# Product-key experts: the whole table streamed and multiplied with all tokens, in place of gathered rows

## The chip, the core and the metric

The kernel runs on one core of a Trainium2 chip. The metric is the device time of one execution in microseconds (us). The engines are named as in the profile: PE is the matrix engine (PEld its weight loads), DVE the vector engine, ACT the scalar engine, POOL the general engine, SP the engine that issues most transfers.

## What is computed

A layer of two blocks on 256 tokens of 1024 floats, all in 32-bit floats. The part that the change touches is the second half of the first block: each token picks 16 rows in each of 8 heads out of a table of 128 x 128 = 16384 rows, and each row has a vector u (1024) and a vector v (1024).

```
q = (hb @ w_q).reshape(PEER_TOKEN_BLOCK, PEER_HEADS, 2, PEER_HALF)
s = jnp.einsum('thpc,hpkc->thpk', q, sub_keys)
top_s, top_i = lax.top_k(s, PEER_TOPK)
cand_s = top_s[:, :, 0, :, None] + top_s[:, :, 1, None, :]
cand_i = top_i[:, :, 0, :, None] * N_KEYS + top_i[:, :, 1, None, :]
fin_s, fin_pos = lax.top_k(cand_s.reshape(...), PEER_TOPK)
idx = jnp.take_along_axis(cand_i.reshape(...), fin_pos, axis=-1)
gates = jax.nn.softmax(fin_s, axis=-1)
act = jax.nn.gelu(jnp.einsum('thkd,td->thk', expert_u[idx], hb), approximate=False)
out = jnp.einsum('thk,thkd->td', gates * act, expert_v[idx])
```

The second block follows: a projection, attention over 8 heads and a recurrent mixer side by side, an output projection, and a mixture of 32 experts of which each token takes 4 (402.7 MB of expert weights, streamed).

## The kernel before

Tokens are two tiles of 128. Weights come in chunks of 1 MB (128 partitions x 2048 floats) through a ring of 12 slots; SP issues them in the order `LOADS`, and a chunk waits until the slot's last user has counted up `chunk_done`. The first block's input projection (`z`, L1785) takes a chunk with 16 products of 128x128 weights and 256 token columns. Then follow the branches (L1853), the output projection per token tile (`mixed_out`, L1868), the queries (`query_block`, L1890) and the scores against the keys (L1906, L1921).

The rows are gathered: for each of 256 picks (`PICKS`: 2 token tiles x 128 picks a token), POOL issues an indirect transfer (L752) that brings, for each of the 128 tokens of the tile, its own row of u and v (8 KB a token, 1 MB a pick) into one of 7 ring slots (`G_SLOTS`). DVE multiplies the u half with the token's vector and sums (`dot`, L1332), ACT makes the weight and a diagonal matrix (`weight`, L876 to L885), and PE multiplies the v half with that diagonal matrix and accumulates (`weighted`, L1933); its end counts up `v_done`, for which POOL waits before it reuses the slot.

The order of the other work is written by hand around the picks. Query blocks, the picking of rows (`selection`, in 15 pieces a group) and, from pick 132 on, all of the second block's work on token tile 0 (generators `attention(0)`, `mixer(0)`, `output(0)`, released by the table `first_slots` through `up_to`) stand between the picks on every engine. Tile 1 of the second block runs after the last pick (`to_end`), since its recurrent state comes from tile 0. Then the 32 experts run (`expert`, L2354, L2385), whose weights arrive in pairs of chunks; the first pairs wait for ring slots and arena that tile 1 sets free.

Of the kernel before, what the change touches and what calls it, by code (L numbers as in the profile page):

```python
# [14 lines left out]
P = 128  # L15
D = 1024
# [47 lines left out]
OUT_BANK = (4, 6)  # L64
# [10 lines left out]
N_PROJ = N_MB + N_RW  # L75
LAST = RW % CW
# [14 lines left out]
def stream_order():  # L91
# [21 lines left out]
C_MB = C_KEYS + 1  # L113
# [28 lines left out]

GROUPS = ((0, 0, 1), (0, 1, 1)) + tuple((tt, h, PAIR) for tt in range(TT) for h in range(0, HEADS, PAIR))[1:]
GROUP_AT = {tt * HK + h * TOPK: g for g, (tt, h, n) in enumerate(GROUPS)}
IDX_AT = {0: 1, TOPK // 2: 2, **{c: g + 2 for c, g in GROUP_AT.items() if c}}
SELECT_AT, PIECES, EXP_PIECE = 9, 15, 9

FIRST_HALF = 11
PIECES_BY = [min(2 * c + 2, PIECES) + max(0, c + 1 - SELECT_AT) for c in range(PICKS)]
# [3 lines left out]

UNITS = ((0, 0), (1, 0), (0, 1), (2, 0), (1, 1), (3, 0), (2, 1), (3, 1))
UNIT = {mt: u for u, mt in enumerate(UNITS)}
BLOCKS_AT = {1: (0, 1, 2, 3), 2: (7, 8, 9, 10), 3: (16, 17, 18, 19), 4: (20, 21, 22, 23), 5: (27, 28, 31, 33),
             6: (38, 40, 42, 44), 7: (48, 50, 52, 54)}
EVAC_LAG = 2
BLOCK_OF = {c: (u, i) for u, at in BLOCKS_AT.items() for i, c in enumerate(at)}
KEPT_AT = {at[3] + 1: u for u, at in BLOCKS_AT.items()}  # L160
SCORED_AT = {at[3] + EVAC_LAG: u for u, at in BLOCKS_AT.items()}
SCORES_KEPT_AT = {at[3] + EVAC_LAG + 1: u for u, at in BLOCKS_AT.items()}

SECOND_AT, TURN_AT = 4, 5

ACT_LAG, PE_LAG = 1, 2


def first_slots():
    at = {"sum": 0, "norm": 1, "gain": 2, "norm1": 3, "xn": 4, "xres": 5, "turn": 6, "msq": 20, "msum": 21, "rms": 22, "qk": 23, "mscore0": 24, "soft": 26,
          "exp": 27, "prob0": 28, "prob1": 28, "mturn0": 30, "mturn1": 31, "att": 33,
          "mixl": 23, "loin": 24, "lora": 26, "sigw": 27, "scan": 29, "mixk": 29, "ksum": 31, "kn": 31, "exps": 32, "mixr": 32,
          "kmod": 33, "rkk": 34, "bonus": 35, "gup": 36, "mixv": 36, "kk": 37, "tilde": 38, "bon": 39, "tok": 40,
          "gram0": 42, "gram1": 43, "nt": 44, "aff": 40, "z1": 64, "wu": 65, "phi0": 71, "phi1": 72, "q2": 78, "yp": 79,
          "ys": 82, "ln1": 88, "ln2": 90, "ln3": 91, "tn0": 99, "tn1": 100, "norm2": 100, "route": 104, "wr": 8, "more": 8}
    for j in range(2 * N_MB):
        at["mb%d.%d" % (j // 2, j % 2)] = 7 + j
# [45 lines left out]
def slot_of(n):  # L225
    if n < C_Q:
        return n % SLOTS
# [2286 lines left out]
```

## Time and profile before

| | |
|---|---|
| runs | 1986.1, 1986.5, 1990.58 us, median 1986.5 |
| profiled execution, span | 1988.1 us (its own time: the page gives the span alone) |
| PE busy | 1732.8 us, 87% |
| DVE busy | 929.6 us, 47% |
| ACT busy | 472.8 us, 24% |
| POOL busy | 289.9 us, 15% |
| moved by transfers | 772.97 MB, mean 389 GB/s |

The busy shares are averages over four stages that differ: projections to about 199 us, the gather to 908 us, tile 1 of the second block to 1072 us, the experts to the end. In the trace each product of 32-bit floats stands as two records, with a weight load each: a `z` chunk has 16 products in the code and 32 records in the trace. A PE row's duration is that of the records one after another, with their latency; the pace is read from start to start.

### The profile page before, as it was taken

The page shows a single profiled execution, that of the slowest core. Times are in us where ns is not written, and L with a number is a line of the kernel's source. Part 1 is how long each engine was busy: PE and PEld are TensorE (multiplying, and loading weights), DVE is VectorE, ACT ScalarE, POOL GpSimd, SP SyncE. Part 2 cuts the span into 40 slices and gives each one's busy share as a digit, 9 for nine tenths or more (in the row PEclk, how much of TensorE's full clock was granted, in tenths as well). Part 3 has the DMA queues.
Part 4 walks back from the last instruction along what each step waited for, and adds up shares of the span by engine and source line. Part 5 has one row for each costly group of instructions (what it writes and reads, how often), then busy time and mean ns, then how long its engine had stood idle before and what let it go on. Part 6 is the DMA issues. An engine that isn't in the chain of part 4 may idle for free.

```text
span 1988.1 us, 29696 instructions
## 1 busy us (share of the span) xinstructions
PE 1732.8 (87%) x12010; PEld 819.9 (41%) x12010; DVE 929.6 (47%) x1998; ACT 472.8 (24%) x1183; POOL 289.9 (15%) x286
## 2 busy tenths in 40 slices
PE   7999977666679877868979999999999999999997
PEld 6888644211135533415764333333333333333332
DVE  4754878788664765654423223222323232323222
ACT  1111434333344633343211011101111011101101
POOL 1000334333433344440000000000000000000000
PEclk9999999767679989978878999999999999999999
DMA  9991999999999999999518999999999999999997
GB/s 387 377 381 70 383 420 418 421 421 421 420 398 420 393 413 420 419 417 384 200 45 355 427 426 427 429 427 427 428 428 427 428 428 428 429 427 427 428 428 298
DMA packets 81849, 772.97 MB, mean 389 GB/s; under 512 B 9076, under 2 KB 9332, under 8 KB 10200
## 3 DMA queue, kind: packets, MB, share of 16 engines
q1 hardware_dynamic: 44192, 500.50, 60.0%
q0 software_dynamic: 36864, 268.45, 32.9%
q10 hardware_dynamic: 696, 2.66, 0.4%
q8 instruction: 69, 1.13, 0.2%
q14 instruction: 28, 0.23, 0.0%
HBM read 770.53 MB, written 1.05 MB: 388 GB/s over the span
## 4 chain that ended last, share of the span: by engine, by line
PE 58%; DMA 23%; DVE 9%; ACT 5%; issue 3%; POOL 1%; ACTq 0%; DVEq 0%; POOLq 0%; SPq 0%
PE psum L2354 18%; DMA ring<-in_expert_uv,arena 15%; PE psum L2385 10%; PE psum L1785 6%; PE psum L1933 5%; DMA ring<-in_w_gate_up 4%; PE psum L2397 3%; PE psum L2056 2%; DMA gates_mats<-in_w_gate_up 2%; DMA arena<-in_w_gate_up 2%; DVE ring L1332 2%; PE psum L1890 2%; PE psum L1976 2%; PE psum L1868 1%; PE psum L1853 1%
## 5 line engine op out<-in xcount | busy, mean ns | idle before, releaser
L1933 PE MATMUL psum<-ring,arena 64*64 64x512 f32 x2048 | 343.2, 756 | 157.4 <-ACT arena L885 152.8
L1332 DVE CUSTOM_DVE_ANT_0 ring<-ring,arena 128x1024 f32<-128x1024 f32 x256 | 312.5, 1225 | 177.3 <-DMA ring<-in_expert_uv,arena 168.5
L752 POOL DMA_INDIRECT ring<-in_expert_uv,arena x256 | 278.7, 1089 | 599.7 <-PE psum L1933 394.9
L2354 PE MATMUL psum<-ring,arena 128*64 128x512 f32 x1248 | 275.1, 594 | 4.1 <-DMA ring<-in_w_gate_up 3.4
L1933 PEld LDWEIGHTS psum<-ring,arena 64*64 64x64 f32 x2048 | 65.3, 153 | 356.8 <-ACT arena L885 327.9
L1730 DVE TENSOR_SCALAR arena<-psum 128x512 f32<-128x512 f32 x32 | 22.1, 692 | 374.3 <-PE psum L2354 374.3
L1045 ACT ACTIVATE arena<-arena 128x512 f32<-128x512 f32 x32 | 20.2, 630 | 732.7 <-DVE arena L1730 732.7
L2354 PEld LDWEIGHTS psum<-ring,arena 128*64 128x64 f32 x1248 | 87.5, 137 | 187.3 <-issue 177.2
L2385 PE MATMUL psum<-ring,arena 128*64 128x512 f32 x608 | 134.7, 595 | 0.7
L2354 PE MATMUL psum<-arena 128*64 128x512 f32 x592 | 132.1, 594 | 0.9 <-DMA arena<-in_w_gate_up 0.9
L876 ACT ACTIVATE arena<-arena 128x1 f32<-128x1 f32 x256 | 51.7, 202 | 318.7 <-DVE arena L1332 316.1
L1785 PE MATMUL psum<-arena,ring 128*128 128x256 f32 x512 | 112.4, 381 | 0.0
L1739 DVE TENSOR_TENSOR arena<-psum,arena 128x512 f32<-128x512 f32 x32 | 22.1, 692 | 188.9 <-PE psum L2385 188.9
L1785 PEld LDWEIGHTS psum<-arena,ring 128*128 128x128 f32 x512 | 97.5, 191 | 13.5 <-issue 0.4
L1742 DVE TENSOR_TENSOR xres<-xres,psum 128x1024 f32<-128x1024 f32 x64 | 75.3, 1218 | 40.8 <-PE psum L2397 40.8
L885 ACT ACTIVATE arena<-ident,arena 128x64 f32<-128x64 f32 x256 | 89.0, 348 | 8.4
L2397 PE MATMUL psum<-arena 64*128 64x512 f32 x256 | 63.6, 611 | 26.8 <-issue 26.8
L2354 PEld LDWEIGHTS psum<-arena 128*64 128x64 f32 x592 | 41.3, 137 | 88.0 <-issue 84.7
L880 ACT ACTIVATE arena<-arena,peer_g 128x1 f32<-128x1 f32 x256 | 75.4, 295 | 8.9
L2385 PEld LDWEIGHTS psum<-ring,arena 128*64 128x64 f32 x608 | 42.9, 137 | 80.0 <-issue 78.5
L1890 PEld LDWEIGHTS psum<-arena,ring 128*128 128x128 f32 x512 | 61.7, 198 | 25.4 <-issue 25.4
L2385 PE MATMUL psum<-arena 128*64 128x512 f32 x320 | 71.5, 596 | 0.0
(362 smaller groups left out, 1898.5 us busy)
## 6 DMA issues: line engine op xcount, KB each, us to landing
ring<-in_w_gate_up SPq DMA_DIRECT2D x78, 2048.0 KB, 29.1
ring<-in_stream SPq DMA_DIRECT2D x91, 1024.0 KB, 13.2
ring<-in_w_down SPq DMA_DIRECT2D x38, 2048.0 KB, 29.4
arena<-in_w_gate_up SPq DMA_DIRECT2D x37, 2048.0 KB, 28.7
arena<-in_w_down SPq DMA_DIRECT2D x20, 2048.0 KB, 28.1
gates_mats<-in_w_gate_up SPq DMA_DIRECT2D x13, 2048.0 KB
gates_mats<-in_w_down SPq DMA_DIRECT2D x6, 2048.0 KB
ring<-in_expert_uv,arena POOLq DMA_INDIRECT x256
```

Source lines behind the costliest of these rows:

```text
L752: pool.indirect_dma_start(ring[:, G_SLOTS[b], :], None, expert_uv, bass.IndirectOffsetOnAxis(peer_i[:, tt, k:k + 1], 0)).then_inc(row_in[b ...
L876: act.activation(one, one, ACT.Gelu).then_inc(weight_step, 1)
L880: act.activation(peer_w[:, 0, c % 4:c % 4 + 1], one, ACT.Copy, scale=peer_g[:, tt, k:k + 1]).then_inc(weight_step, 1)
L885: act.activation(diag[:, c % 4, :], ident2[:], ACT.Copy, scale=peer_w[:, 0, c % 4:c % 4 + 1]).then_inc(diag_ready, 1)
L1332: dve.tensor_tensor_reduce(u, u, h2[tt], 1.0, 0.0, ALU.mult, ALU.add, peer_h[:, tt, k:k + 1]).then_inc(dot_done, 1)
L1742: dve.tensor_tensor(xres[:, tt, :], xres[:, tt, :], psum[:, (6, 3)[tt]:(8, 5)[tt], :].rearrange("p a c -> p (a c)"), ALU.add).then_inc(acc ...
L1785: last = pe.matmul(psum[:, bank, c * T:(c + 1) * T], wide(n)[:, k, c * P:(c + 1) * P], acts[:, k, :], start=(k == 0), stop=(k == KD - 1))
L1890: last = pe.matmul(psum[:, bank, o:o + P], wide(n)[:, k, cs], h2T[:, k, ts], start=(k == 0), stop=(k == KD - 1), skip_group_check=True)
L1933: last = pe.matmul(psum[o:o + 64, 6 * tt + h, :], diag[rows, c % 4, :], rows_of[b][rows, 1, h * 512:(h + 1) * 512], start=(k == 0), stop=( ...
L2354: last = pe.matmul(psum[CAP * h:CAP * h + CAP, gu, :], x, w[:, at:at + 512], start=False, stop=(kt == GU_CHUNKS - 1), skip_group_check=True)
L2385: last = pe.matmul(psum[CAP * h:CAP * h + CAP, 5, :], a_in, w[:, i * D + h * 512:i * D + h * 512 + 512], start=False, stop=(kt == KD - 1), ...
L2397: last = pe.matmul(psum[:, (6, 3)[tt] + h, :], sct[rows, tt, :], ye[rows, :], start=True, stop=True)
```

## The change

Nothing is gathered any more. The table is laid out as 64 chunks of u (`hidden`, two groups of 128 rows a chunk, transposed) and 64 chunks of v (`summed`) in the ordinary stream, 134.2 MB in all. `hidden(i)` multiplies a chunk of u with all 256 tokens (16 products of 256 columns), and ACT writes the gelu of it into `acts`, which holds the value of all 16384 rows for all tokens: half of it in 8 ring slots, half in the arena. The picking runs in one go (8 groups), without row numbers. A grid of gates is made for each token and half of the first key: `onehots` builds two sets of one-hot rows on DVE (the second one weighted by the gate), `grid` multiplies them on PE (one product of 128x128 weights and 64 columns a token and half), and `weigh` multiplies `acts` with it on DVE, 8 tokens at a time. `summed(i)` multiplies the weighted values with a chunk of v (8 products of 512 columns). The u and v chunks use 4 ring slots. Tile 0 of the second block runs after that, before tile 1. The arena grows from 20480 to 24256 floats.

```diff
-    for kind, n in (("br", N_BR), ("o1", N_O1), ("q", N_Q), ("keys", 1)):
+    for kind, n in (("br", N_BR), ("o1", N_O1), ("q", N_Q), ("keys", 1), ("u", N_UV), ("v", N_UV)):
...
-        seq += rw + mb if tt else mb + rw
+        seq += rw + mb
...
+ACT_SLOTS = 8
+UV_SLOTS = SLOTS - ACT_SLOTS
...
-            for c in range(PICKS):
...
-                pool.indirect_dma_start(ring[:, G_SLOTS[b], :], None, expert_uv,
-                                        bass.IndirectOffsetOnAxis(peer_i[:, tt, k:k + 1], 0)).then_inc(row_in[b], 16)
...
+            def hidden(i):
+
+                act.wait_ge(chunk_done, C_U + i + 1)
+                if i == N_UV // 2:
+                    act.wait_ge(gate_made, 2)
+                h, a = 2 * i // HALF, 2 * i % HALF
+                act.activation(acts[h][:, a:a + 2, :], psum[:, i % 2, :].rearrange("p (a t) -> p a t", a=2),
+                               ACT.Gelu).then_inc(gel_out, 1)
...
+            for i in range(N_UV):
+                hidden(i)
+                if i == EXP_AFTER:
+                    act.wait_ge(exp_in, 1)
+                    act.activation(peer_g[:], peer_g[:], ACT.Exp).then_inc(exp_out, 1)
...
+            def onehots(q):
...
+                dve.tensor_tensor(a_of(q),
+                                  iota_k[:, h * HALF:(h + 1) * HALF].unsqueeze(1).to_broadcast(sh),
+                                  picked[:, 0, n * GT:(n + 1) * GT].unsqueeze(2).to_broadcast(sh), ALU.is_equal)
+                for j in range(GT):
+                    t = n * GT + j
+                    ins = dve.tensor_scalar(b_of(q)[:, j, :], iota_k, picked[:, 1, t:t + 1], picked[:, 2, t:t + 1],
+                                            ALU.is_equal, ALU.mult)
...
+            def weigh(q):
...
+                w = acts[h][:, :, n * GT:(n + 1) * GT]
+                dve.tensor_tensor(w, w, psum[:, 4 + q % 2, :].rearrange("p (j a) -> p a j", j=GT),
+                                  ALU.mult).then_inc(w_made, 1)
...
+            def hidden(i):
...
+                if i >= 2:
+                    pe.wait_ge(gel_out, i - 1)
+                w = slot(n).rearrange("p (a k e) -> p a k e", a=2, k=KD)
+                for j in range(2):
+                    for k in range(KD):
+                        last = pe.matmul(psum[:, i % 2, j * T:(j + 1) * T], w[:, j, k, :], h2T[:, k, :],
+                                         start=(k == 0), stop=(k == KD - 1))
...
+            def grid(q):
+
+                pe.wait_ge(onehot_ready, q + 1)
+                if q >= 2:
+                    pe.wait_ge(w_made, q - 1)
+                for j in range(GT):
+                    last = pe.matmul(psum[:, 4 + q % 2, j * HALF:(j + 1) * HALF], b_of(q)[:, j, :], a_of(q)[:, j, :],
+                                     start=True, stop=True)
...
+            def summed(i):
...
+                if i % (N_UV // 2) == 0:
+                    pe.wait_ge(w_made, N_GT * (2 * i // N_UV + 1))
+                    pe.wait_ge(gel_out, N_UV)
+                for j in range(2):
+                    a = 2 * i + j
+                    for tt in range(TT):
+                        for h in range(2):
+                            at = j * D + h * 512
+                            last = pe.matmul(psum[:, 6 * tt + h, :], acts[a // HALF][:, a % HALF, tt * P:(tt + 1) * P],
+                                             slot(n)[:, at:at + 512], start=(a == 0), stop=(a == NK - 1),
+                                             skip_group_check=True)
...
-            first = [started(attention(0)), started(mixer(0)), started(output(0))]
-            for c in range(PICKS):
-                weighted(c)
...
+            for i in range(N_UV // 2):
+                hidden(i)
+            pick_turns()
+            for i in range(N_UV // 2, N_UV):
+                hidden(i)
+                grid(i - N_UV // 2)
+            for i in range(N_UV // 2):
+                summed(i)
+                grid(i + N_UV // 2)
+            for i in range(N_UV // 2, N_UV):
+                summed(i)
...
+            for tt in range(TT):
+                to_end([started(attention(tt)), started(mixer(tt)), started(output(tt))])
```

What this does to the order on PE, at the first picks. Before, PE has a pick's products (L1933) and a query block (L1890) by turns, with a tile turn (L1770) and scores (L1906) between them:

```order
L1890 MATMUL psum<-arena,ring 128x128 x8
L1933 MATMUL psum<-ring,arena 64x512 x8
L1770 MATMUL psum<-ident,arena 128x128 x8
L1906 MATMUL psum<-ring,arena 128x128 x4
L1933 MATMUL psum<-ring,arena 64x512 x8
```

Now, from the last scores (L1811) on, PE has the first 32 chunks of u in a row (L1829, `hidden`), six turns of the picked numbers and gates (L1838, `pick_turns`), and then by turns a chunk of u and 8 products of the grid (L1847, `grid`):

```order
L1811 MATMUL psum<-ring,arena 128x128 x8
L1829 MATMUL psum<-arena,ring 128x256 x512
L1838 MATMUL psum<-ident,arena 128x128 x2
L1838 MATMUL psum<-ident,peer_g 128x128
L1838 MATMUL psum<-ident,arena 128x128 x2
L1838 MATMUL psum<-ident,peer_g 128x128
L1829 MATMUL psum<-arena,ring 128x256 x16
L1847 MATMUL psum<-arena 128x64 x8
```

The gathered products are gone from PE's row, and the chunks stand there instead.

On PE in tile 0 of the second block. Before, its products (turns of the attention L2006, key sums L2077, projections L2056, attention sums L2015) stand between picks:

```order
L2006 MATMUL psum<-ident,arena 128x128 x4
L2077 MATMUL psum<-arena,headblk 128x512
L2056 MATMUL psum<-arena,ring 128x128 x8
L1933 MATMUL psum<-ring,arena 64x512 x4
L2056 MATMUL psum<-arena,ring 128x128 x8
L1933 MATMUL psum<-ring,arena 64x512 x4
L2015 MATMUL psum<-arena 64x128 x8
```

Now tile 0 begins (L1966 idle products, L1673 the turn, L1977 a router sum, L1998 the projection) when the last 32 chunks of v (L1863, `summed`) are through:

```order
L1847 MATMUL psum<-arena 128x64 x8
L1863 MATMUL psum<-ring 128x512 x8
L1847 MATMUL psum<-arena 128x64 x8
L1863 MATMUL psum<-ring,arena 128x512 x256
L1966 MATMUL psum<-ones,ident 128x512 x5
L1673 MATMUL psum<-ident,arena 128x128 x8
L1977 MATMUL psum<-gates_mats,modcols 128x32 x8
L1998 MATMUL psum<-arena,ring 128x128 x16
```

Tile 0 has moved from among the picks to a place of its own.

On DVE, in the first picks before, a pick's dot (L1332) stands between pieces of the picking:

```order
L1332 ISA ring,arena<-ring,arena 128x1024
L1332 ISA arena 128x1
L1243 MAX arena<-arena 128x8 x2
L1245 MAX_INDEX arena<-arena 128x8 x2
L1332 ISA ring,arena<-ring,arena 128x1024
L1332 ISA arena 128x1
L1247 MATCH_REPLACE arena<-arena 128x128 x2
```

Now the picking is through before the turned numbers are copied (L1213), and then come the steps of the grid, each one comparison of 512 columns (L1223), eight of 128 (L1228) and the weighing of the step before (L1239):

```order
L1213 COPY arena<-psum 128x3x128 x2
L1223 TENSOR_TENSOR arena<-arena 128x512
L1228 TENSOR_SCALAR arena<-arena 128x128 x8
L1223 TENSOR_TENSOR arena<-arena 128x512
L1228 TENSOR_SCALAR arena<-arena 128x128 x8
L1239 TENSOR_TENSOR ring<-ring,psum 128x64x8
```

The 256 dots are gone from DVE, and 64 steps of the grid stand there.

## Rows read from the trace of the kernel before

**Rows 1.** Stretches: us, busy us of each engine (count), granted clock, DMA share, GB/s

```profile
20.00:120.00 100.00, 100.00 (x486) 85.71 (x485) 64.08 (x73) 10.06 (x18) 0.00 (x0) 1.00 0.94 382
199.00:908.00 709.00, 539.12 (x4625) 241.90 (x4624) 491.74 (x1175) 296.35 (x897) 277.09 (x255) 0.84 1.00 411
908.00:1072.00 164.00, 142.11 (x2076) 113.66 (x2074) 69.18 (x164) 38.38 (x74) 0.00 (x0) 0.83 0.55 219
1072.00:1988.00 916.00, 869.53 (x4288) 303.80 (x4284) 258.97 (x447) 109.38 (x159) 0.00 (x0) 1.00 0.99 421
```

**Rows 2.** Waits, 199 to 908 us: who waited for whom, us, times, longest

```profile
POOL ring L752 <- PE psum L1933: 394.9, 212, 7.6
...
ACT arena L876 <- DVE arena L1332: 316.1, 191, 7.0
DVE ring L1332 <- DMA ring<-in_expert_uv,arena: 168.5, 148, 3.4
```

**Rows 3.** The page's transfer queues: packets, MB, share of 16 engines

```profile
q0 software_dynamic: 36864, 268.45, 32.9%
```

**Rows 4.** Timeline of PE, three chunks of `z`: start, us, what, records

```profile
44.19 20.99 PE L1785 MATMUL psum<-arena,ring 128*128 128x256 f32 x96
65.11 0.64 PE L1799 MATMUL psum<-arena,ones 128*32 128x256 f32 x8
```

**Rows 5.** Timeline of PE around the first queries

```profile
168.46 7.31 PE L1853 MATMUL psum<-arena,ring 128*128 128x128 f32 x64
175.60 1.04 PE L1770 MATMUL psum<-ident,arena 128*128 128x128 f32 x8
177.51 5.60 PE L1890 MATMUL psum<-arena,ring 128*128 128x128 f32 x48 [0.87 <-ACT arena L785]
182.94 0.61 PE L1921 MATMUL psum<-ring,arena 128*128 128x128 f32 x4
...
194.63 14.08 PE L1868 MATMUL psum<-ring,arena 128*128 128x256 f32 x64 [0.91 <-DVE arena L1190]
208.64 1.09 PE L1933 MATMUL psum<-ring,arena 64*64 64x512 f32 x8
```

**Rows 6.** Timeline of PEld: two neighbouring loads of 512-column products

```profile
978.51 0.19 PEld L1983 LDWEIGHTS psum<-arena,headblk 128*128 128x128 f32 x1 [0.24 <-issue]
978.94 0.19 PEld L1983 LDWEIGHTS psum<-arena,headblk 128*128 128x128 f32 x1 [0.24 <-issue]
```

**Rows 7.** Timeline of PE: blocks of 16 records with 32 and with 128 columns

```profile
590.82 2.05 PE L1976 MATMUL psum<-arena,ring 128*128 128x128 f32 x16
592.80 1.09 PE L1933 MATMUL psum<-ring,arena 64*64 64x512 f32 x8
...
1059.12 2.08 PE L2278 MATMUL psum<-gates_mats,arena 128*128 128x32 f32 x16
1061.03 1.93 PE L2023 MATMUL psum<-ones,ident 128*128 128x512 f32 x2
```

**Rows 8.** DVE and ACT by line and shape: busy us, mean ns

```profile
L1277 DVE TENSOR_TENSOR arena<-arena,iota 128x512 f32<-128x512 f32 x14 | 9.7, 689 | 0.2
...
L1301 DVE FIND_INDEX8 arena<-arena 128x8 uint32<-128x256 f32 x16 | 6.5, 419 | 0.0
...
L825 ACT ACTIVATE arena<-psum 128x512 f32<-128x512 f32 x8 | 4.8, 597 | 50.3 <-PE psum L1785 50.3
```

**Rows 9.** Timeline of DVE: four scalings of 128 columns, and the next

```profile
946.48 0.88 DVE L1487 TENSOR_SCALAR arena<-arena,cols 128x128 f32<-128x128 f32 x4
947.39 0.69 DVE L1491 SCALAR_TENSOR_TENSOR arena<-arena 128x512 f32<-128x512 f32 x1
```

**Rows 10.** Timelines of PE and DVE: last pick, tile 1, first expert

```profile
906.18 1.99 PE L1933 MATMUL psum<-ring,arena 64*64 64x512 f32 x8 [0.84 <-ACT arena L885]
...
992.71 2.28 DVE L1366 TENSOR_REDUCE gsm<-arena 128x8 f32<-128x2048 f32 x1
...
1062.24 0.19 DVE L1645 TENSOR_TENSOR picks<-picks,peer_g 128x32 f32<-128x32 f32 x1
...
1071.70 13.95 PE L2354 MATMUL psum<-ring,arena 128*64 128x512 f32 x64 [0.75 <-DVE arena L1706]
```

More of the change, by code:

```diff
@@ L75 @@
 N_PROJ = N_MB + N_RW
+N_UV = NK // 2
+HALF = NK // 2
+GT = 8
+N_GT = T // GT
 LAST = RW % CW
@@ L143 @@
[L143 to L154, printed above, removed]
-UNIT = {mt: u for u, mt in enumerate(UNITS)}
@@ L156 @@
[L156 to L168, printed above, removed]
@@ L171, in first_slots @@
[L171 to L179, printed above, removed]
-    for j in range(2 * N_RW):
-        at["rw%d.%d" % (j // 2, j % 2)] = 19 + j
-    for lv in range(1, 6):
-        at["pow%d" % lv] = 42 + 4 * lv
-    for c in range(4):
-        at["fg%d" % c] = 67 + c
-        at["st%d" % c] = 73 + 2 * c
-        at["om%d" % c] = 84 + c
-        at["or%d" % c] = 93 + c
-    return {k: HK + 4 + v for k, v in at.items()}
@@ L192 @@
-SLOT = first_slots()
-assert max(SLOT.values()) < PICKS
-ORDER = """sum norm gain norm1 xn turn xres more rw0.0 rw0.1 rw1.0 rw1.1 mixl rw2.0 rw2.1 loin rw3.0 lora rw3.1 sigw mixk scan rw4.0 rw4.1 ksum kn
+ACT_SLOTS = 8
+UV_SLOTS = SLOTS - ACT_SLOTS
+PER_SLOT = CHUNK // (2 * T)
+EXP_AFTER = 28
+LOADS = list(range(C_V + 36))
+for _k in range(ACT_SLOTS):
+    LOADS += [C_MB + _k] + list(range(C_V + 36 + 3 * _k, C_V + 39 + 3 * _k))
+LOADS += list(range(C_V + 60, C_MB)) + list(range(C_MB + ACT_SLOTS, C_MOE))
@@ L197 @@
+assert sorted(LOADS) == list(range(C_MOE))
+UNITS = ((0, 0), (1, 0), (0, 1), (1, 1), (2, 0), (2, 1), (3, 0), (3, 1))
+UNIT = {mt: u for u, mt in enumerate(UNITS)}
+GROUPS = tuple((tt, PAIR * m, PAIR) for m, tt in UNITS)
+ORDER = """sum norm gain norm1 xn turn wr xres more rw0.0 rw0.1 rw1.0 rw1.1 mixl rw2.0 rw2.1 loin rw3.0 lora rw3.1 sigw mixk scan rw4.0 rw4.1 ksum kn
 rw5.0 rw5.1 exps mixr kmod rw6.0 rw6.1 rkk rw7.0 bonus rw7.1 mixv gup kk mb0.0 mb0.1 tilde mb1.0 mb1.1 bon mb2.0 mb2.1 aff mb3.0 mb3.1 msq
@@ L209, in started @@
     return [gen, next(gen)]
-def up_to(pick, progs):
-    for prog in progs:
-        while prog[1] is not None and SLOT[prog[1]] <= pick:
-            next_stage(prog)
 def to_end(progs):
@@ L478, in build @@
         gate_made = sem("gate_made")
-        idx_ready = sem("idx_ready")
-        row_in = [sem(f"row_in{i}") for i in range(GB)]
-        dot_done = sem("dot_done")
-        weight_step = sem("weight_step")
-        diag_ready = sem("diag_ready")
-        v_done = sem("v_done")
+        gel_out = sem("gel_out")
+        picked_mm = sem("picked_mm")
+        onehot_ready = sem("onehot_ready")
+        grid_mm = sem("grid_mm")
+        w_made = sem("w_made")
+        peer_sum = sem("peer_sum")
         stored = sem("stored")
@@ L1911, in key_scores @@
                 if u == len(UNITS) - 1:
-                    pe.wait_ge(s_mm, len(UNITS) + 1)
+                    pe.wait_ge(s_mm, len(UNITS))
                     pe.sem_inc(chunk_done, 1)
-            def first_scores(h):
-                chunk(C_KEYS)
-                pe.wait_ge(q_out, h + 1)
-                for i in range(2):
-                    hp = 2 * h + i
-                    last = pe.matmul(psum[:, 6 + h, i * NK:(i + 1) * NK], qT[0][:, hp, 0:P],
-                                     slot(C_KEYS)[:, hp * NK:(hp + 1) * NK], start=True, stop=True)
-                last.then_inc(s_mm, 1)
@@ new lines, in summed @@
+            def summed(i):
+                n = C_V + i
+                chunk(n)
+                if i % (N_UV // 2) == 0:
[3 more added lines that the diff above has]
+                    a = 2 * i + j
+                    for tt in range(TT):
+                        for h in range(2):
[3 more added lines that the diff above has]
+                                             skip_group_check=True)
+                last.then_inc(chunk_done, 1)
```

399 lines of the change are left out of this document (155 added, 244 removed).

## The prediction

> **What bounds the kernel now.** I read the stretches first. The gather, 199 to 908 us, moves 411 GB/s with the transfer engines busy all the time, while PE is busy 539 of 709 us [rows 1]. The waits of that stretch name the circle: POOL waits 394.9 us for PE to free a slot, ACT waits 316.1 us for a dot, and DVE waits 168.5 us for a gathered row [rows 2]; each of them waits for the next, and the only member without slack is the transfer. The gather's own queue moves 268.45 MB [rows 3], and with the chunks that go beside it the 709 us are those bytes at that rate. So before, this stage costs what its bytes cost, and it hides work: the queries, the picking and the whole of token tile 0 of the second block. Tile 1 (908 to 1072 us) follows at a granted clock of 0.83 and half-busy transfers; that is a chain of dependent steps. The experts, 1072 to 1988 us, move 421 GB/s in all their 916 us: bound by their weights.
>
> The third view is the timeline of PE in the input projection, the nearest thing to the new stage. A `z` chunk has the very shape of a u chunk, 16 products of 128x128 weights and 256 columns. Three chunks go from 44.19 to 65.11 us, 6.97 us each, 32 records at 218 ns [rows 4]. In that stretch PE is busy 100 of 100 us at a granted clock of 1.00, its upper level of 2.4 GHz, and the transfers move 382 GB/s, less than they can [rows 1]. PE is thus the limit there, and a chunk that takes 2.55 us to load (1.049 MB at 411 GB/s) takes 6.97 us to multiply.
>
> **What the change removes.** The bytes of the table fall from 268 to 134 MB, and the circle of POOL, DVE, ACT and PE is gone. The gather's 709 us go. What they hid doesn't go: queries, picking and tile 0 have to be placed again.
>
> **Queries.** Up to the turn of tile 0's rows, at 176.6 us, nothing changes. Then four branches (7.31 us for 64 records), the 0.9 us wait and the second projection (14.0 us) follow at once, since query blocks no longer stand between: it ends at 199.2 us, where before it ended at 208.64 [rows 5]. Eight query units of 64 records at 114 ns (the pace of the branches, of the same shape) are 58.4 us; scores about 0.9 us a unit (8 records, by the row with 4), a turn 1.0 us and waits for copies 1.5 us [rows 5]. Sum 68 us: the first u chunk begins at 267 us.
>
> **The products of the table.** u: 64 chunks x 6.97 = 446 us [rows 4]. v: 8 products of 512 columns a chunk, 16 records; neighbouring loads of such records start 0.43 us apart [rows 6], so 6.88 us a chunk, and 64 x 6.88 = 440 us. If v goes at the u pace, 6 us more. Loads stay hidden: 2.55 us of every 6.9, four slots deep.
>
> **The grid.** 64 steps of 8 products with 64 columns, 16 records each. No row has 64 columns in such blocks, so I bound it. A block of 16 records with 32 columns takes 1.91 us, one with 128 columns between other blocks 1.98 us [rows 7]: with fewer columns than 128 the weight load sets the pace, and fewer columns gain nothing. I take 2.0 us, 128 us in all. If only columns counted it would be half, 64 us less; if each load's 0.19 us [rows 6] were exposed in full, 16 x 0.19 = 3.0 us, 64 us more. The Trainium skill ("TensorE: Matmul & The Clock Gate", section "LDWEIGHTS (loading the stationary operand)") has a load take its columns over 1.2 GHz, 107 ns for 128. By that rule a step would be an estimated 1.7 us and the whole time about 18 us less; the trace's blocks stand at 119 to 124 ns a record, a little above it.
>
> **What DVE and ACT do beside it.** A grid step on DVE is one comparison of 512 columns (0.69 us [rows 8]), eight of 128 (0.91 us for four [rows 9], so 1.82) and one weighing of 512 (0.69), 3.2 us against 8.9 on PE, so PE hides it. PE's wait for `w_made` and `onehot_ready` has only the next chunk queued behind it, and both are two steps ahead. Picking: 8 groups of 30 searches at no more than 0.5 us (the 256-wide one has 0.419 [rows 8] plus its short load), seven operations of 0.69 and five short ones, under 21 us a group and 168 in all. It has from the first scores, near 216 us, to ACT's exponential after the 29th u chunk, near 469 us. A gelu of 512 columns on ACT is like the 597 ns of a sigmoid [rows 8], under a tenth of a chunk. So these cost nothing; without that cover they would be 64 x 3.2 and 168 us. Exposed are the six turns (1 us) and two waits where the weighed values must be complete before `summed(0)` and `summed(32)`, about 1.2 us each.
>
> The stage is 446 + 440 + 128 + 3.4 = 1018 us, from 267 to 1285 us.
>
> **Tile 0.** It follows the last v chunk, and tile 1 follows it, because every engine has one after the other in its order. Its cost is taken from tile 1, whose code is the same: from the last pick's end at 908.2 us to the last routing step on DVE, 1062.4 us, 154 us [rows 10]. I take off 2 us for the sums of the picks, which are counted apart, and an estimated 5 us because its attention sees half the keys (the maximum over 2048 scores alone took 2.28 us [rows 10]): 147 us. Bounds: 130 if more of the chain shrinks with the keys, 165 if its scalings on ACT, eight in place of four, and slower clock stretches add up. The four additions of the result are 2.8 us in place of 2.1.
>
> **Tile 1 and the experts.** From the last pick to the first expert before is 163.5 us (908.2 to 1071.70 [rows 10]), and from there 916 us. The first expert weights wait for the same chunks of tile 1 as before, so I leave both as they are.
>
> **The sum.** End of the products 1285 in place of 908.2: +376.8. Additions +0.7, tile 0 +147. Together +524.5 on 1988.1 is 2512.6 us. The profiled span stands 1.6 us above the median of the runs; against the median I forecast **2511 us**, 26% slower.
>
> **Rivals.** First, the other side: **the chunks go at the pace of their loads**. Were PE faster than the transfers, a chunk would take 2.55 us: 128 x 2.55 + 128 for the grid + 3 = 457 us in place of 1018, and the time 1950 us, faster than before. It decides where the stage falls under 493 us (1018 - 524.5), which is 2.83 us a chunk or 88 ns a record of 256 columns. Against it stands the same shape at 218 ns with PE busy throughout [rows 1, 4]; for it, only that the loads could. I give it 3%, and 1% to a pace that happens to end within 0.3% of before. The Trainium skill ("TensorE: Matmul & The Clock Gate", section "Back-to-back issue gap") states a rule that leads here: a warm product takes its columns over 2.4 GHz plus 2.5 ns, 109 ns for 256 columns, an estimated 1.75 us a chunk. By that rule the loads would be the limit; the trace speaks against it for 32-bit floats, where a product is two records and takes 436 ns.
>
> Second, **the grid becomes the bound**: `grid(q)` waits for DVE if a step there exceeds 8.9 us. At 12 us a step, 64 x 3.1 us more, 2710 us. For it: the weighing reads PSUM and the values with strides, which no row here does at 512 columns. Against it: 3.2 us leaves a factor of 2.8. 4%.
>
> Third, **the clock falls**: the gather's stretch shows 0.84, with PE waiting a quarter of the time [rows 1]. If the 64 chunks with grid steps between ran at 1.2 GHz, 64 x 6.9 = 443 us more, about 2950 us. Against it: PE waits for nothing there, and the `z` stretch holds 1.00. 2%.
>
> That the gather stays in some form is excluded by the order of the instructions: no indirect transfer is left.
>
> **How the numbers follow.** The forecast's case has 90%. The range takes in the grid's two bounds (64 us either way) and part of tile 0's: 2450 to 2580 us. Slower by over 0.3%, about what a measurement of this kernel can tell from no change: 90 + 4 + 2 = 96%; within 0.3%: 1%; faster: 3%.
>
> **What would show it.** Right: PE at a clock of 1.00 and nearly no idle time from 267 to about 1285 us; u chunks 6.97 us apart, with a grid step 8.9 to 9.0; v chunks alone 6.9; transfers at 120 to 150 GB/s there; DVE through its picking by 390 us; tile 0 some 147 us between the last v product and tile 1; 916 us of experts. Wrong: idle time of PE before L1847 or L1829 with DVE or ACT as its releaser, chunks near 2.6 us, a clock under 0.9 in the stage, or a tile 0 outside 130 to 165 us.

## The result, and the profile after

The changed kernel takes **2497.0 us** (median of 3 runs, 2496.9 to 2497.3) where the kernel before takes 1986.5 us: a ratio of 1.256, 95% interval 1.254 to 1.259. It is slower by a quarter. The forecast was 2511 us, range 2450 to 2580. The profiled execution of after spans 2495.5 us. One execution of the first two-byte kernel below, the one that was profiled, took 2119.9 us at a granted clock of 0.83 where its others took 1922 to 1924 us at 0.96; it stands in no ratio here.

Read first, as for [rows 1], the stretches: start and end, length, busy us of PE, PEld, DVE, ACT and POOL (instructions in brackets), granted clock, DMA share, GB/s. The rows are: 32 u chunks alone, 32 u chunks with grid steps, 32 v chunks with grid steps, 32 v chunks alone, tile 0, tile 1, the experts.

```profile
263.00:484.00 221.00, 221.00 (x1024) 194.57 (x1025) 75.89 (x301) 23.26 (x36) 0.00 (x0) 1.00 0.44 148
484.70:763.00 278.30, 278.30 (x1538) 251.75 (x1536) 110.04 (x330) 20.35 (x34) 0.00 (x0) 1.00 0.36 122
763.80:1041.70 277.90, 277.09 (x1024) 154.54 (x1024) 104.25 (x311) 0.00 (x0) 0.00 (x0) 1.00 0.36 121
1041.70:1261.60 219.90, 219.83 (x513) 97.41 (x514) 0.00 (x0) 0.00 (x0) 0.00 (x0) 1.00 0.53 185
1264.30:1417.50 153.20, 123.64 (x2028) 106.16 (x2027) 61.06 (x153) 34.30 (x73) 0.00 (x0) 0.86 0.35 122
1417.50:1577.70 160.20, 134.26 (x2070) 109.81 (x2068) 66.77 (x160) 38.43 (x74) 0.00 (x0) 0.88 0.42 153
1577.70:2495.00 917.30, 870.02 (x4288) 303.94 (x4288) 259.10 (x449) 109.49 (x159) 0.00 (x0) 1.00 0.99 421
```

What to see: for a whole millisecond PE has next to no idle time and a granted clock of 1.00, and the transfers move 121 to 185 GB/s, where the gather moved 411 [rows 1]. (The 185 of the fourth row is above the 120 to 150 that I gave: eight chunks of the second block are loaded beside the last v chunks.) The bound has gone from the transfers to PE. The last row is the expert stage of before, 917 us in place of 916.

The same from the costliest groups of the page (line, engine, shapes, count, busy us, mean ns, idle time ahead of them): the two rows for `summed` (L1863) and those for `hidden` (L1829) and `grid` (L1847) show next to no idle time ahead.

```profile
L1829 PE MATMUL psum<-arena,ring 128*128 128x256 f32 x2048 | 449.2, 380 | 0.1
...
L1863 PE MATMUL psum<-ring 128*128 128x512 f32 x512 | 226.8, 596 | 0.8 <-issue 0.8
L1863 PE MATMUL psum<-ring,arena 128*128 128x512 f32 x512 | 220.0, 592 | 0.8 <-issue 0.8
...
L1847 PE MATMUL psum<-arena 128*128 128x64 f32 x1024 | 121.2, 272 | 0.0
```

The timelines of PE and DVE give the marks for the account: the first u chunk; a u chunk, a grid step, the next u chunk; then the four additions after the last product, tile 0's first operation (`L1315`), tile 1's first, and the first expert.

```profile
262.99 37.36 PE L1829 MATMUL psum<-arena,ring 128*128 128x256 f32 x172
...
484.73 7.07 PE L1829 MATMUL psum<-arena,ring 128*128 128x256 f32 x32
491.64 1.89 PE L1847 MATMUL psum<-arena 128*128 128x64 f32 x16
493.37 6.91 PE L1829 MATMUL psum<-arena,ring 128*128 128x256 f32 x31
...
1261.78 2.48 DVE L1305 TENSOR_TENSOR xres<-xres,psum 128x512 f32<-128x512 f32 x4 [220.11 <-PE psum L1863]
1264.29 1.22 DVE L1315 CUSTOM_DVE_ANT_0 arena<-xres 128x1024 f32<-128x1024 f32 x1
...
1417.54 1.22 DVE L1315 CUSTOM_DVE_ANT_0 arena<-xres 128x1024 f32<-128x1024 f32 x1
...
1577.68 13.95 PE L2282 MATMUL psum<-ring,arena 128*64 128x512 f32 x64 [0.75 <-DVE arena L1609]
```

The products of a grid step begin at 491.64 and the next chunk at 493.37: 1.73 us, nothing between. The account against [rows 10]: the products end at 1261.7 where the last pick ended at 908.2, +353.5 us; from there to tile 1 155.8 us in place of 2.2, +153.6; tile 1 to the first expert 160.1 in place of 161.3, -1.2; the experts +1.4. That makes +507.3, and the spans differ by 507.4 us. So some 70% of the loss lies in the products and 30% in tile 0, which no longer has a cover.

### The profile page after: what moved, and what is told of

The parts are those of the page before. It is cut to its first block, busy times and chain, and to the rows that moved or that the text cites. A ratio compares the mean times of both kernels' runs of the same rounds, so it can differ in the third digit from the quotient of the medians.

```text
span 2495.5 us, 32763 instructions
## 1 busy us (share of the span) xinstructions
PE 2375.7 (95%) x14074; PEld 1445.7 (58%) x14074; DVE 830.8 (33%) x2064; ACT 261.0 (10%) x440; POOL 10.4 (0%) x31
## 3 DMA queue, kind: packets, MB, share of 16 engines
HBM read 636.31 MB, written 1.05 MB: 255 GB/s over the span
## 4 chain that ended last, share of the span: by engine, by line
PE 85%; DMA 7%; DVE 5%; issue 2%; ACT 1%; POOL 0%; DVEq 0%; SPq 0%; POOLq 0%; ACTq 0%
PE psum L1829 18%; PE psum L1863 18%; PE psum L2282 14%; PE psum L2313 8%; PE psum L1688 4%; PE psum L1847 4%; DMA ring<-in_w_gate_up 3%; PE psum L1795 2%; PE psum L1998 2%; PE psum L2325 2%; DMA gates_mats<-in_w_gate_up 2%; DMA arena<-in_w_gate_up 2%; PE psum L1919 1%; PE psum L1756 1%; PE psum L1771 1%
## 5 line engine op out<-in xcount | busy, mean ns | idle before, releaser
L1829 PE MATMUL psum<-arena,ring 128*128 128x256 f32 x2048 | 449.2, 380 | 0.1
L1829 PEld LDWEIGHTS psum<-arena,ring 128*128 128x128 f32 x2048 | 386.6, 190 | 51.5 <-issue 0.3
L1863 PE MATMUL psum<-ring 128*128 128x512 f32 x512 | 226.8, 596 | 0.8 <-issue 0.8
L1863 PE MATMUL psum<-ring,arena 128*128 128x512 f32 x512 | 220.0, 592 | 0.8 <-issue 0.8
L1863 PEld LDWEIGHTS psum<-ring,arena 128*128 128x128 f32 x512 | 97.2, 190 | 122.9 <-issue 122.9
L1863 PEld LDWEIGHTS psum<-ring 128*128 128x128 f32 x512 | 94.8, 190 | 108.1 <-issue 108.1
L1228 DVE TENSOR_SCALAR arena<-arena 128x128 f32<-128x128 f32 x512 | 136.7, 345 | 0.0
L1847 PEld LDWEIGHTS psum<-arena 128*128 128x128 f32 x1024 | 124.4, 192 | 17.0 <-issue 15.3
L2282 PE MATMUL psum<-arena 128*64 128x512 f32 x592 | 132.1, 594 | 0.9 <-DMA arena<-in_w_gate_up 0.9
L1847 PE MATMUL psum<-arena 128*128 128x64 f32 x1024 | 121.2, 272 | 0.0
L1688 PE MATMUL psum<-arena,ring 128*128 128x256 f32 x512 | 111.7, 380 | 0.0
L1688 PEld LDWEIGHTS psum<-arena,ring 128*128 128x128 f32 x512 | 97.0, 191 | 13.3 <-issue 0.4
```

The lines of the kernel that those rows point to most:

```text
L1228: ins = dve.tensor_scalar(b_of(q)[:, j, :], iota_k, picked[:, 1, t:t + 1], picked[:, 2, t:t + 1], ALU.is_equal, ALU.mult)
L1688: last = pe.matmul(psum[:, bank, c * T:(c + 1) * T], wide(n)[:, k, c * P:(c + 1) * P], acts[:, k, :], start=(k == 0), stop=(k == KD - 1))
L1829: last = pe.matmul(psum[:, i % 2, j * T:(j + 1) * T], w[:, j, k, :], h2T[:, k, :], start=(k == 0), stop=(k == KD - 1))
L1847: last = pe.matmul(psum[:, 4 + q % 2, j * HALF:(j + 1) * HALF], b_of(q)[:, j, :], a_of(q)[:, j, :], start=True, stop=True)
L1863: last = pe.matmul(psum[:, 6 * tt + h, :], acts[a // HALF][:, a % HALF, tt * P:(tt + 1) * P], slot(n)[:, at:at + 512], start=(a == 0), sto ...
L2282: last = pe.matmul(psum[CAP * h:CAP * h + CAP, gu, :], x, w[:, at:at + 512], start=False, stop=(kt == GU_CHUNKS - 1), skip_group_check=True)
```

## The experiments

TensorE, VectorE and ScalarE below are PE, DVE and ACT. My theory: TensorE's records (two for each product of 32-bit floats) set the pace of the new stage, and tile 0 costs its length because nothing runs beside it. The rivals: the loads of the table set the pace; VectorE or ScalarE does, through the exchange of buffers; the grid lies in time that would be lost anyway.

### Tile 0 without its cover, in the kernel before

In each of the three engines' programs the steps of tile 0 move out of the loop over the picks, behind it:

```diff
             for c in range(PICKS):
                 weighted(c)
                 ...
+            for c in range(PICKS):
                 up_to(c + PE_LAG, first)
             to_end(first)
```

> The kernel before, with one thing changed: tile 0's attention and scan, which it worked off between the picks of the gather, run only when the last pick is done; the gather itself stays. It gives the price of the lost cover by itself. My theory: tile 0's work takes some 150 us alone (147 in the forecast; in the changed kernel the profile shows 153.3 us from tile 0's norm to tile 1's), and the gather gains back what tile 0's 18 chunks took of its transfers: all but the five that fit into free slots early, 13 to 18 chunks of 1.05 MB at 421 GB/s, 32 to 45 us. So 1986.5 + 150 - 32 to 45 = about 2091 to 2105 us, with the last pick 30 to 45 us earlier than in [rows 10]. First rival: the gather's pace does not depend on those chunks; then it ends where it did, and the time is about 2137 us. Second rival: tile 0's work slowed the gather by much more than its transfers (its instructions stood between the picks on three engines); then the last pick is over 80 us earlier, and the time is under 2060 us.

Measured: 2113.5 us (2112.1 to 2115.0), ratio 1.065 (1.0625 to 1.067). The marks in its trace, in order: the last block of the last pick, tile 0's first operation, tile 1's first, the first expert; then the stretches of the gather and of tile 0 with the columns as above.

```profile
868.21 1.99 PE L1935 MATMUL psum<-ring,arena 64*64 64x512 f32 x8 [1.37 <-ACT arena L885]
...
869.29 1.23 DVE L1408 CUSTOM_DVE_ANT_0 arena<-xres 128x1024 f32<-128x1024 f32 x1
...
1032.00 1.22 DVE L1408 CUSTOM_DVE_ANT_0 arena<-xres 128x1024 f32<-128x1024 f32 x1
...
1191.66 13.95 PE L2357 MATMUL psum<-ring,arena 128*64 128x512 f32 x64 [0.75 <-DVE arena L1708]
```

```profile
199.00:870.00 671.00, 483.26 (x2600) 137.91 (x2599) 434.23 (x1019) 249.78 (x812) 250.66 (x254) 0.72 1.00 412
870.00:1032.00 162.00, 129.22 (x2028) 112.92 (x2025) 62.76 (x157) 35.32 (x74) 0.00 (x0) 0.77 0.31 112
```

The last pick ends at 870.2 in place of 908.2: 38.0 us earlier, inside the 32 to 45 that tile 0's chunks were worth at the gather's rate; the rate itself stays (412 GB/s, [rows 1] has 411), and the stretch moves 276.7 MB in place of 291.3. From the last pick to the first expert it takes 321.5 us in place of 163.5, so tile 0 adds 158.0. Both rivals fall. So hiding tile 0 was worth 122 us of the span (2110.3 against 1988.1), and not its 158: it cost the gather 38.

The time is 8 us above my upper figure: from its norm to tile 1's, tile 0 took 162.7 us (2.1 of them the additions of tile 1's picks) at a granted clock of 0.77, where after has 153.3 at 0.86. PE is idle for 33 us of it in place of 30, and busy 5.6 us longer with as many records. Its steps stand in another order here, the one that they had between the picks; but such a difference comes without it. Six of the traces in this document have tile 0 in after's order (after, half the columns, one of eight, loads alone, and the two with two-byte operands whose traces are shown), and there it took 150.3, 152.6, 153.1, 153.3, 160.2 and 162.5 us, at 0.88, 0.85, 0.84, 0.86, 0.79 and 0.81. What lowers the clock isn't shown.

### Half the columns of the u products

```diff
-    last = pe.matmul(psum[:, i % 2, j * T:(j + 1) * T], w[:, j, k, :], h2T[:, k, :],
+    last = pe.matmul(psum[:, i % 2, j * T:j * T + P], w[:, j, k, :], h2T[:, k, 0:P],
```

> The changed kernel, in which the product of a u chunk takes only the first 128 of the 256 token columns; the products of the other 128 tokens are left out. The loads, the number of records, the GELUs, the grid and the v chunks stay. My theory, that TensorE's records set the pace of the stage: a chunk falls from 6.91 us to 32 records of about 0.113 us (the pace that 128 columns have elsewhere in the trace), 3.6 us; 64 chunks give back 64 x 3.3 = 211 us, and the time is about 2286 us. Rival, that the loads set it (148 GB/s in this stretch, four slots): nothing changes, 2497 us. Rival, that the exchange of buffers with ScalarE (one GELU of 0.6 us a chunk, two banks) or VectorE's grid step (3.5 us) sets a floor: the chunks without the grid reach 3.6 us and the steps with it stay above 5.4 us, so the time lies between 2290 and 2400 us.

Measured: 2281.0 us (2 runs). PE's timeline from the end of the first 32 chunks, and the additions after the last product:

```profile
377.35 0.38 PE L1838 MATMUL psum<-ident,arena 128*128 128x128 f32 x2
...
1048.76 2.48 DVE L1305 TENSOR_TENSOR xres<-xres,psum 128x512 f32<-128x512 f32 x4 [220.11 <-PE psum L1863]
```

The 32 chunks run from 262.9 to 377.35 us, 3.58 us each, and the products end 213.0 us earlier (1048.76 for 1261.78), where 211 were expected. The same loads now come at nearly twice the rate (283 GB/s in place of 148), and PE still doesn't wait for them. Loads, ScalarE and VectorE are out as the bound of these chunks. It also shows what a record with 128 columns costs: 112 ns, half of one with 256.

### One of eight products of a grid step

```diff
-                for j in range(GT):
+                for j in range(0, GT, 8):
                     last = pe.matmul(psum[:, 4 + q % 2, j * HALF:(j + 1) * HALF], b_of(q)[:, j, :], a_of(q)[:, j, :],
```

> The changed kernel, in which a step of the grid makes one of its eight products and leaves out the other seven; the one-hot rows and the weighing on VectorE stay. My theory: the grid's products are not hidden by anything, and a step of 16 records costs TensorE 1.73 us; with 2 records it is about 0.22 us, 64 steps give back 64 x 1.5 = 97 us, and the time is about 2400 us. Rival, that they lie in time that TensorE would wait anyway (for VectorE's 3.5 us a step): the time stays at 2497 us, and waits of the same length appear ahead of the chunks.

Measured: 2395.9 us (2 runs). The additions after the last product:

```profile
1162.54 2.48 DVE L1305 TENSOR_TENSOR xres<-xres,psum 128x512 f32<-128x512 f32 x4 [220.11 <-PE psum L1863]
```

99.2 us earlier than in after, 1.55 us for each of 64 steps and 14 records: 111 ns a record. The grid's products lie on the path in full.

### Loads, with the products left out

The loops over the products of a chunk are cut (here the one of `hidden`; `summed` and `grid` likewise):

```diff
-                    for k in range(KD):
+                    for k in range(1):
```

> The changed kernel in float with nearly all products of the table left out: a u chunk makes 2 of its 16, a v chunk 2 of its 8, a grid step 1 of its 8; all loads, GELUs, one-hot rows and weighings stay. It shows the pace of the loads through the four slots with TensorE out of the way. My theory: the loads could go at about 2.5 us a chunk, as the expert stage's 421 GB/s; the first 32 chunks then end near 345 us, the 64 steps with the grid go at VectorE's 3.5 us, the last 32 at 2.5 us, and the products end near 655 us instead of 1261.7. Rival: four slots cannot hold that pace, and a chunk without the grid takes 4 us or more (a chunk took a median of 4.9 us from issue to landing in the changed kernel).

Measured: 1886.1 us (one run). PE in two v chunks without grid, then PE from one step with the grid to the next, and the additions on DVE:

```profile
571.72 1.98 PE L1863 MATMUL psum<-ring,arena 128*128 128x512 f32 x4 [0.51 <-DMA ring<-in_stream]
574.23 1.99 PE L1863 MATMUL psum<-ring,arena 128*128 128x512 f32 x4 [0.53 <-DMA ring<-in_stream]
```

```profile
482.72 0.44 PE L1847 MATMUL psum<-arena 128*128 128x64 f32 x2 [1.04 <-DVE arena L1228]
482.99 1.94 PE L1863 MATMUL psum<-ring 128*128 128x512 f32 x4
485.96 0.43 PE L1847 MATMUL psum<-arena 128*128 128x64 f32 x2 [1.04 <-DVE arena L1228]
...
654.19 2.48 DVE L1305 TENSOR_TENSOR xres<-xres,psum 128x512 f32<-128x512 f32 x4 [95.56 <-PE psum L1863]
```

Now PE waits for the transfers, 2.5 us a chunk where v chunks follow one another. Over the last 32 it is 3.0 us on average (558.7 to 654.2 us), as the eight chunks of the second block come between; the transfers move 413 GB/s there, so four slots do carry the stream at full rate. In the steps with the grid PE waits for VectorE (`L1228`, the one-hot rows), 3.24 us a step. The products end at 654 us, where 655 was expected, and that is luck in part: the steps took some 13 us less than at 3.5 us each, the last 32 chunks some 15 us more than at 2.5. VectorE's step is 3.2 us as the prediction had it (my expectations added the durations of overlapping instructions to 3.5); three of its rows in this run:

```profile
479.93 0.68 DVE L1223 TENSOR_TENSOR arena<-arena 128x512 f32<-128x512 f32 x1
480.53 2.13 DVE L1228 TENSOR_SCALAR arena<-arena 128x128 f32<-128x128 f32 x8
482.58 0.68 DVE L1239 TENSOR_TENSOR arena<-arena,psum 128x512 f32<-128x512 f32 x1
```

The floor under this way of computing, with PE out of the way, is thus some 390 us for the stage; with products of floats it takes 998.6.

### Two-byte operands for the products of the table

ScalarE copies each landed chunk into one of two two-byte buffers (`half_of`), the turned tokens once; the GELU and the weighing write two-byte values.

```diff
+            def halved(m):
+                n = C_U + m
+                act.wait_ge(landed[slot_of(n)], uses(n))
+                if m >= 2:
+                    act.wait_ge(chunk_done, n - 1)
+                act.copy(half_of[m % 2], slot(n)).then_inc(cast_out, 1)
...
-    last = pe.matmul(psum[:, i % 2, j * T:(j + 1) * T], w[:, j, k, :], h2T[:, k, :],
+    last = pe.matmul(psum[:, i % 2, j * T:(j + 1) * T], w[:, j, k, :], h2Tb[:, k, :],
```

> The changed kernel with two-byte operands (bfloat16) for the u and v products alone: ScalarE copies each landed chunk into a two-byte buffer (two buffers), the turned tokens once; the GELU writes two-byte activations. The same bytes are loaded, the grid stays in float. My theory, that the price of the change is the records of a float product (two for each, each 0.216 us for 256 columns): a chunk then has 16 records instead of 32 and takes half of 6.9 us or less, 1.7 to 3.5 us. If each record also becomes shorter, the loads (1.05 MB at the 421 GB/s of the expert stage, 2.5 us) or ScalarE's copy and GELU (about 2.5 us) set a chunk without the grid, and PE with the grid's 1.73 us, or VectorE's 3.5 us, sets the 64 steps with it: 64 x 2.6 + 64 x 3.5 = 390 us instead of 998.6, and the time is about 1890 us. If the records keep their length: 64 x 3.5 + 64 x 5.2 = 557 us, about 2055 us. Rival, that loading the whole table sets the pace whatever TensorE does: still about 2497 us. Rival, that the table cannot be loaded at 421 GB/s through four slots: at 4.9 us from issue to landing and four in flight, about 2.5 us a chunk or slower; at 4 us a chunk about 2010 us.

Measured: 1924.0 us, ratio to the kernel before 0.969 (0.967 to 0.971): **faster than both**. The same kernel again, for its profile:

> The kernel with two-byte operands for the u and v products a second time, for a profile of an undisturbed run: about 1924 us. My theory of where its gain comes from: the stage of the products takes some 425 us in place of 998.6; a u chunk alone goes at the pace of its load or of ScalarE's copy and GELU (1.89 + 0.60 us), 2.5 to 2.7 us; a step with the grid at 3.5 us, by VectorE's 3.5 us or TensorE's 1.73 + 1.73 us; tile 0, tile 1 and the experts are as long as in the changed kernel. Rival: part of the gain comes from behind the stage; then tile 0 or the experts are shorter by over 10 us.

Measured: 1931.1 us (2 runs, another chip), ratio 0.972 (0.970 to 0.975). PE: a chunk alone; then chunk, grid step, chunk with the grid in floats; and the additions on DVE:

```profile
346.02 1.91 PE L1848 MATMUL psum<-arena 128*128 128x256 bf16 x16 [0.50 <-ACT arena L821]
348.51 1.91 PE L1848 MATMUL psum<-arena 128*128 128x256 bf16 x16 [0.58 <-ACT arena L821]
...
403.42 1.91 PE L1848 MATMUL psum<-arena 128*128 128x256 bf16 x16
405.17 1.90 PE L1866 MATMUL psum<-arena 128*128 128x64 f32 x16
406.90 1.91 PE L1848 MATMUL psum<-arena 128*128 128x256 bf16 x16
...
690.12 2.48 DVE L1323 TENSOR_TENSOR xres<-xres,psum 128x512 f32<-128x512 f32 x4 [97.47 <-PE psum L1883]
```

A chunk has 16 records in place of 32 and takes 1.75 us (403.42 to 405.17) in place of 6.91: a quarter, since each record is also half as long. The Trainium skill ("FP8 and Floating Point Precision", section "TensorE Precision Notes") says that a true 32-bit product makes four passes through the array; this ratio of 3.95 agrees. The products end at 690 in place of 1261.8, 571.7 us earlier, and the span is 564.4 us shorter: the gain lies in the stage, and what follows it is 7.3 us longer (its tile 0 is the one of 162.5 us named above). The time is 34 to 41 us above the 1890 that I gave: a chunk without the grid took 3.1 us on average, not 2.6 (98 us for the last 32), since ScalarE's copy waits for a transfer and for PE in turn, and eight chunks of the second block are loaded beside the last v chunks.

### The grid in two bytes too

```diff
-        def b_of(q):
-            return area(q % 2 * GT * NK, GT, NK)
+        def b_of(q):
+            return area(q % 2 * GT * NK, GT * NK // 2).bitcast(mybir.dt.bfloat16).rearrange("p (j a) -> p j a", j=GT)
```

(`a_of` and the numbers it is compared with likewise.)

> As the one before, and the grid's one-hot rows and gates in two bytes too, so that a step of the grid has 8 records in place of 16. It tells which engine sets the 64 steps with the grid there. If TensorE sets them (1.73 us of chunk and 1.73 us of grid), a step falls by up to 0.9 us to the next limit, VectorE's 3.5 us or its shorter two-byte form, and the time is 1870 to 1920 us. If VectorE sets them at 3.5 us and its operations stay as long with two bytes, nothing changes: 1924 us within 6.

Measured: 1892.8 us (1887.2 to 1898.3), ratio to the kernel before **0.953** (0.950 to 0.956). PE in one step, then PEld in it, then DVE from one weighing (`L1259`) to the next, and the additions:

```profile
483.74 0.41 PE L1868 MATMUL psum<-arena 128*128 128x64 bf16 x8 [0.40 <-DVE arena L1248]
483.99 1.89 PE L1885 MATMUL psum<-arena,ring 128*128 128x512 bf16 x8
486.72 0.41 PE L1868 MATMUL psum<-arena 128*128 128x64 bf16 x8 [0.85 <-DVE arena L1248]
```

```profile
483.74 0.29 PEld L1868 LDWEIGHTS psum<-arena 128*128 128x128 bf16 x8 [0.89 <-DVE arena L1248]
```

```profile
483.60 0.68 DVE L1259 TENSOR_TENSOR arena<-arena,psum 128x512 bf16<-128x512 bf16 x1
484.20 0.68 DVE L1243 TENSOR_TENSOR arena<-arena 128x512 bf16<-128x512 bf16 x1
484.80 1.86 DVE L1248 TENSOR_SCALAR arena<-arena 128x128 bf16<-128x128 bf16 x8
486.59 0.68 DVE L1259 TENSOR_TENSOR arena<-arena,psum 128x512 bf16<-128x512 bf16 x1
...
657.46 2.48 DVE L1325 TENSOR_TENSOR xres<-xres,psum 128x512 f32<-128x512 f32 x4 [100.97 <-PE psum L1885]
```

In the two-byte kernel above TensorE set the steps at 3.5 us (1.75 + 1.73, no idle time). Now a step takes 2.98 us and PE waits 0.85 us of it for VectorE, which goes from weighing to weighing without a pause: VectorE has become the bound of these steps. The products end at 657, three us from where they ended with the products left out (there with VectorE's longer float step). Streaming the whole table does pay, then, once its products cost a quarter.

### Idle products for tile 0

```diff
                     yield "or%d" % n
-                    if tt and n == 0:
+                    if n == 0:
                         idle_products(3, 1)
```

(the same at two places beside it; `tt` is the token tile)

> The changed kernel, in which tile 0 too gets the idle products (on ones and the identity, their result unused) that tile 1 has ahead of the last normalisation, the output product and the last turns. It tests why tile 0 took 153.3 us and not the 147 of the forecast: in the trace its output product (32 records) takes 9.75 us at a granted clock of 0.74, where tile 1's takes 7.17 us at 1.00. My theory: with them the product takes about 7.2 us, tile 0 about 150.5 us, the time about 2494 us, three less than 2497. Rival: the clock there has another cause, or the idle products stand in the way; then tile 0 stays at 153 us or grows by their 3 to 5 us.

Measured: 2497.4 us (2495.9 to 2500.3), no gain. First tile 0's output product in after, then the same in this kernel; then tile 0's and tile 1's first operation here, a product of tile 1's routing, and the first expert:

```profile
1401.99 9.75 PE L2194 MATMUL psum<-ring,arena 128*128 128x256 f32 x32 [5.62 <-DVE arena L1533]
```

```profile
1400.59 7.17 PE L2193 MATMUL psum<-ring,arena 128*128 128x256 f32 x32 [1.29 <-DVE arena L1533]
...
1265.13 1.22 DVE L1315 CUSTOM_DVE_ANT_0 arena<-xres 128x1024 f32<-128x1024 f32 x1
...
1413.78 1.22 DVE L1315 CUSTOM_DVE_ANT_0 arena<-xres 128x1024 f32<-128x1024 f32 x1
...
1573.21 3.24 PE L2248 MATMUL psum<-arena 128*64 128x512 f32 x8
...
1579.50 13.95 PE L2281 MATMUL psum<-ring,arena 128*64 128x512 f32 x64 [0.75 <-DVE arena L1609]
```

The product of the same routing step in the kernel before:

```profile
1065.52 3.15 PE L2321 MATMUL psum<-arena 128*64 128x512 f32 x8
```

The output product behaves as the theory says: it takes 7.17 us, where the seven traces without these idle products have 8.6 to 10.1, and tile 0 takes 148.7 us in place of 153.3. But tile 1 takes 165.7 us to the first expert in place of 160.1, at a granted clock of 0.84 in place of 0.88, the experts 2.6 us less, and the total is where it was. The routing product takes 3.24 us where after has 1.94, but 3.15 in the kernel before: the slower stretch is there without the idle products too, so that they caused it isn't shown. Without them tile 0 took 150.3 to 162.5 us and tile 1 155.8 to 161.3 in the traces of this document; a gain of some 3 us is less than that.

## Why the prediction held, point by point

- **PE becomes the bound and loads stay hidden.** Shown: next to no idle time of PE over the stage, and half the columns give back 213.0 us where 211 were worked out. The load rival ("the chunks go at the pace of their loads") needed 2.83 us a chunk to come out faster; the chunk took 6.91 in floats. With two-byte operands PE is no longer the limit, and the kernel comes out faster than before, as that rival said; the pace was then set by loads, ScalarE's copy and VectorE by turns, and not by the loads alone.
- **u chunk 6.97 us from the `z` chunks** [rows 4]: 6.91 alone (221.1 us for 32 from 262.99 to 484.07), 6.97 beside the grid. The nearest shape in the old trace was good to 1%.
- **v chunk 6.88 us from loads 0.43 us apart** [rows 6]: 219.8 us for 32 alone, 6.87; beside the grid 6.93.
- **The grid, 2.0 us a step**: the term most out. It measured 1.73, and 64 steps are 17 us less. Both blocks that bounded it [rows 7] stand alone between other work, at 119 and 124 ns a record; in a stage without a gap, 16 records take 16 x 108 ns. Where the single blocks lose the rest isn't shown. The estimate by the Trainium skill's rule for loading weights ("TensorE: Matmul & The Clock Gate", section "LDWEIGHTS (loading the stationary operand)"), 1.7 us, was the better one. My bound "columns alone count, half of it" is refuted for floats: a record with 64 columns takes 108 ns, one with 128 takes 112.
- **Queries 68 us**: 65.7 (197.26 to 262.99), and they began 1.9 us earlier, so the stage started 4 us early. The waits for copies that I had added did not occur.
- **Three waits, 3.4 us**: 0.66 for the turns and 0.82 and 0.83 for the weighed values, 2.3.
- **VectorE's step 3.2 us and picking under 168 us**: 3.24 measured where VectorE alone sets the step, by two errors that cancel (from start to start the eight comparisons take 2.05 us and not 1.82, an operation with 512 columns 0.60 and not 0.69). Picking ended near 341 us, 127 us for its eight groups, and VectorE then waited 124.8 us for ScalarE's exponential. All of it was hidden; the second rival ("the grid becomes the bound") would have needed a step 2.7 times as long.
- **The clock**: 1.00 in all four stretches; the third rival is refuted.
- **Tile 0, 147 us**: 153.3 in after's trace, too low by 6; the same steps took 150.3 to 162.5 in the other traces. The 5 us that I took off for half the keys aren't there: from the turns ahead of the scores to the output product (`L2041` to `L2194`) tile 0 takes 69.4 us and tile 1 71.4, only 2 us less, and the slow output product gives them back (9.75 us where tile 1's takes 7.17).
- **Tile 1 and the experts as they were**: 160.1 for 161.3 and 917.8 for 916.4 us.

On the end of the products nearly all errors point one way: start -4, u -2, grid -17, waits -1, v +1, together -23 us. Tile 0 gives 6 back, so that the sum of 2512.6 stands 17 us above the span of 2495.5. That the forecast came within 0.6% rests on the mechanism and on the two large terms, u and v; part of it is that the errors of the grid and of tile 0 have opposite signs.

One reading in the prediction needs a limit: "they hid work, what they hid doesn't go" is right, but the cover was not free. Taking tile 0 out of the gather gave 38 us back, so its place there was worth 122 us and not its length.

## What to carry to other kernels

Before trading gathered bytes for a dense product, compare the two prices for the same megabyte: here a chunk of 1.05 MB of a 32-bit table takes 2.5 us to load and 6.9 us to multiply with 256 tokens, so half the bytes took 998.6 us where the gather without tile 0, but with the queries and the picking under it, took 671. The data type of the product decides it: at 1.75 us a chunk, with operands rounded to two bytes, the same plan wins 3 to 5%. (The table itself stayed in 32 bits; one that lies in memory in two bytes would halve what either plan moves, and that wasn't tried.) And work that a slow stage hides has to be priced twice, as what it costs uncovered and as what it took from the stage it was hidden in.

## What the chip showed that was not expected

- Eight weight loads of 128 two-byte columns with their 64-column products take 0.25 us (483.74 to 483.99), 31 ns each, where a float record of the same shape takes 108: a factor of 7 for the step, 3.5 a record. The Trainium skill ("TensorE: Matmul & The Clock Gate", section "Weight-path perf modes — Fast Weight Load (FWL) and DoubleRow") says that full 128-column weights of a type other than 32-bit float are loaded faster; the trace agrees. The 107 ns for a load of 128 columns by the Trainium skill's rule ("TensorE: Matmul & The Clock Gate", section "LDWEIGHTS (loading the stationary operand)") fit the float records here and not the two-byte ones.
- Comparing with two-byte operands shortened VectorE's step only from 3.24 to 2.98 us: the eight comparisons went from 2.13 to 1.86 us, the 512-column operations stayed at 0.68.
- A chain of dependent steps has no fixed length: the same steps of tile 0 took 150.3 to 162.5 us from trace to trace, at granted clocks from 0.88 down to 0.79, and one routing product 1.94 or 3.15 us. A change that is worth a few microseconds there can't be read from one trace. What sets the clock in these stages stays open.
